# Loading x once, as rows, in a hybrid conv, attention and PEER block on eight cores: the key projections take their x from TensorE transposes

## The chip, the cores and the metric

One Trainium2 chip, the program on 8 of its cores. Each core has TensorE (PE), VectorE (DVE), ScalarE (ACT), GpSimd (POOL) and SyncE (SP, which only issues transfers), an SBUF and a PSUM of 8 banks, and 16 DMA engines that bring data from HBM. Metric: device microseconds of the slowest core, median of several runs.

## The reference, cut to what matters

One decoder layer on 512 tokens of width 1024, float32:

```python
h, bg, cg, q, k, v, gates = split(x @ w_in)             # widths 1024 x 6, then 2048
y_conv = bg * causal_conv3(cg * h)
q, k   = partial_rope(q), partial_rope(k)               # first 16 of 64 dims of each half head
a      = softmax(q1 k1) - lam * softmax(q2 k2)          # 8 heads, causal
y_attn = rmsnorm(a @ v, subln_g) * (1 - lam_init)
m      = sig(g_A) * (y_conv @ w_conv_out) + sig(g_B) * (y_attn @ w_attn_out)
x = layernorm(ALPHA * x + m @ w_o)
x = layernorm(ALPHA * x + PEER(x))
# PEER: 8 heads x 16 experts per token out of 16384; each expert is a row of u_tab and a row of v_tab (1024 wide)
```

## The kernel before, in words

Each core owns 64 tokens; the keys and what attention reads of x it computes for all 512. There is no traffic between cores.

**Weights as panels.** The launch code cuts all weights, and x, into 112 panels of [128, 1024] float32 (0.524 MB) in the order of `ORDER` (L69). SyncE loads them in pairs into a ring of 24 slots (`Ring`, L146): pair n goes to slots 2n and 2n + 1 modulo 24, and from the 13th pair on it waits until `used` has reached 2 (n - 12) + 2 (L164). `used` is counted up by TensorE when it is done with a panel (L188, L403, L489). The first six panels are loaded one by one, with a semaphore each (`EARLY`, L75). Between the pairs SyncE issues a few small tensors (`others`, L383); before the loads of `w_o` comes `load_keys` (L1009), which waits for all eight products of the attention (`ax_done`).

**x is loaded twice.** `x` (4 panels right behind `k0`) holds x transposed, [feature, token], for the keys. `x_rows` (4 panels behind `c`) holds x as rows, [token, feature], for the products of the attention probabilities with x (L562 to L570), which stand in for the values.

**The start.** Keys are made in three TensorE passes of numbers split into a high and a low part: hi x hi, lo x hi, hi x lo. ScalarE copies each panel of x to `x_hi` (L679) and each key panel to `wk_hi` (L646); VectorE subtracts to `x_lo` (L774), GpSimd to `wk_lo` (L404). Key block 0 (`key(0)`, L446) follows the panels of x as they land: its 24 matmuls of 512 tokens are sorted by panel. Small matmuls on zeros (`keep_clock`, L476) fill the idle time of TensorE. Keys 1 to 3, the queries of the own tokens, keys 4 and 5 follow; behind two thirds of key 5 the queries are transposed (`turn_queries`), for which VectorE has to have made the sine tables (L753 to L761, once x_lo is complete), rotated keys 0 to 3 (L793 to L804) and rotated the queries (L812 to L815).

**The rest in order on TensorE.** scores 0, 1; `b`; keys 6, 7; `h`, `c` (L478 to L493); the gates; products of probabilities and x (L568, 96 matmuls); values (L585); `conv_out`, `attn_out`, `w_o` (L184); the first layer norm; then PEER: queries from `pq01` and `pq23` (L184), scores, and on VectorE the choice of the 16 best of each fold (`pick`, L1199). GpSimd then gathers 64 times 128 rows of `u_tab` and 64 times of `v_tab` (L1053) into the same ring, 8 in flight; VectorE makes dot products of the first (L1255), TensorE sums the second (L1129). The slots of the first 24 gathers are those of the last 24 panels.

## Time and profile before

| | us |
|---|---|
| median of 3 runs (lowest, highest) | 416.34 (411.75, 442.48) |
| the profiled execution | 415.22 |
| its span on the slowest core, core 6 | 413.4 |
| spans of cores 0 to 7 | 408.7, 412.2, 411.8, 403.7, 406.0, 410.3, 413.4, 411.2 |
| busy on core 6: PE, DVE, ACT, POOL | 282.3, 209.4, 64.7, 173.2 |
| mean granted TensorE clock, share of full | 0.844 to 0.857 |

The profile is that of one execution. Times in rows are from the start of the core's span; L numbers are lines of the kernel; a row says which engine did what, from which tiles into which, how often, and what ended the idle time before it. PEld are TensorE's weight loads.

### The profile page before, as it was taken

The page shows a single profiled execution, that of the slowest core. Times are in us where ns is not written, and L with a number is a line of the kernel's source. Part 1 is how long each engine was busy: PE and PEld are TensorE (multiplying, and loading weights), DVE is VectorE, ACT ScalarE, POOL GpSimd, SP SyncE. Part 2 cuts the span into 40 slices and gives each one's busy share as a digit, 9 for nine tenths or more (in the row PEclk, how much of TensorE's full clock was granted, in tenths as well). Part 3 has the DMA queues.
Part 4 walks back from the last instruction along what each step waited for, and adds up shares of the span by engine and source line. Part 5 has one row for each costly group of instructions (what it writes and reads, how often), then busy time and mean ns, then how long its engine had stood idle before and what let it go on. Part 6 is the DMA issues. An engine that isn't in the chain of part 4 may idle for free.

```text
span 413.4 us, 4446 instructions; the slowest of 8 cores (403.7 to 413.4 us)
## 1 busy us (share of the span) xinstructions
PE 282.3 (68%) x1660; PEld 157.2 (38%) x1660; DVE 209.4 (51%) x484; ACT 64.7 (16%) x108; POOL 173.2 (42%) x152
## 2 busy tenths in 40 slices
PE   7999989899999999985681096708540076300764
PEld 5685736422348875543340052404210032100431
DVE  1798997516310321237079985778037810387103
ACT  3433033152311220111023110010000000000100
POOL 3281340072000000005656877766467755576710
PEclk9999999999999999999685575957985579855698
DMA  7999999999999999998999999999999999999991
GB/s 163 319 332 339 331 329 336 341 335 332 299 276 344 334 301 315 350 364 268 289 331 321 323 295 322 312 331 321 318 322 323 328 317 321 317 326 326 310 328 48
DMA packets 29359, 128.53 MB, mean 311 GB/s; under 512 B 4097, under 2 KB 4745, under 8 KB 22554
## 3 DMA queue, kind: packets, MB, share of 16 engines
q0 software_dynamic: 18656, 67.15, 50.5%
q1 hardware_dynamic: 10384, 60.90, 44.8%
q10 hardware_dynamic: 298, 0.20, 0.3%
q8 instruction: 13, 0.21, 0.2%
q14 instruction: 8, 0.07, 0.1%
HBM read 127.98 MB, written 0.26 MB: 310 GB/s over the span
## 4 chain that ended last, share of the span: by engine, by line
DMA 36%; PE 32%; DVE 18%; issue 11%; POOL 2%; ACT 1%; SPq 0%; DVEq 0%; POOLq 0%
DMA ring<-in_v_tab,expert 18%; DMA ring<-in_u_tab,expert 9%; DMA ring<-in_panels 9%; PE proj L184 7%; PE scores L1129 6%; PE scores L568 5%; DVE ring L1255 4%; PE proj L487 4%; PE scores L462 3%; POOL ring L1053 2%; PE turn L493 2%; PE proj L585 2%; PE turn L283 1%; DVE kT L804 1%; DVE k_partner L799 1%
## 5 line engine op out<-in xcount | busy, mean ns | idle before, releaser
L1129 PE MATMUL scores<-ring,diagonal 128*64 128x256 f32 x512 | 82.0, 448 | 107.1 <-DVE diagonal L1266 83.8
L1053 POOL DMA_INDIRECT ring<-in_u_tab,expert x64 | 65.6, 1025 | 129.4 <-DVE expert L1240 94.3
L1255 DVE SCALAR_TENSOR_TENSOR ring<-ring,x_both 128x1024 f32<-128x1024 f32 x64 | 77.2, 1225 | 63.9 <-DMA ring<-in_u_tab,expert 61.8
L1129 PEld LDWEIGHTS scores<-ring,diagonal 128*64 128x64 f32 x512 | 41.3, 158 | 148.2 <-DVE diagonal L1266 86.0
L1053 POOL DMA_INDIRECT ring<-in_v_tab,expert x64 | 72.8, 1137 | 33.6 <-issue 16.8
L404 POOL TENSOR_TENSOR wk_lo<-ring,wk_hi 128x1024 fp32r<-128x1024 f32 x8 | 20.8, 2611 | 35.0 <-ACT wk_hi L646 34.9
L184 PE MATMUL proj<-ring,own 128*64 128x512 f32 x128 | 28.3, 595 | 0.0
L184 PE MATMUL proj<-ring,x1T 128*64 128x256 f32 x128 | 19.0, 452 | 6.6 <-DMA ring<-in_panels 6.3
L1181 ACT ACTIVATE weight<-dots 128x16 f32<-128x16 f32 x4 | 0.9, 216 | 136.3 <-DVE ring L1255 136.3
L415 POOL TENSOR_TENSOR rows_lo<-ring,rows_hi 128x1024 fp32r<-128x1024 f32 x4 | 9.5, 2397 | 23.9 <-ACT rows_hi L672 23.9
L487 PE MATMUL proj<-ring,own 128*64 128x512 f32 x64 | 15.5, 604 | 1.2 <-issue 1.2
L184 PEld LDWEIGHTS proj<-ring,x1T 128*64 128x64 f32 x128 | 10.3, 161 | 14.5 <-DMA ring<-in_panels 8.6
L184 PEld LDWEIGHTS proj<-ring,own 128*64 128x64 f32 x128 | 8.8, 137 | 17.5 <-issue 17.5
L462 PE MATMUL scores<-x_hi,wk_hi 128*128 128x512 f32 x48 | 12.9, 401 | 1.8 <-ACT x_hi L679 1.8
L462 PE MATMUL scores<-x_hi,wk_lo 128*128 128x512 f32 x48 | 12.6, 394 | 0.0
L462 PE MATMUL scores<-x_lo,wk_hi 128*128 128x512 f32 x48 | 12.6, 394 | 0.1
L232 DVE BATCH_NORM_STATS2 ln_stats<-scores 128x6 f32<-128x256 f32 x2 | 0.9, 432 | 23.0 <-PE scores L1129 23.0
L914 DVE TENSOR_TENSOR conv<-zT,conv_w 128x512 f32<-128x512 f32 x2 | 1.4, 692 | 19.1 <-ACT zT L729 19.0
L774 DVE TENSOR_TENSOR x_lo<-ring,x_hi 128x1024 fp32r<-128x1024 f32 x4 | 5.9, 1494 | 10.1 <-ACT x_hi L679 10.1
L462 PEld LDWEIGHTS scores<-x_hi,wk_hi 128*128 128x128 f32 x48 | 8.6, 188 | 5.3 <-issue 1.6
L646 ACT ACTIVATE wk_hi<-ring 128x1024 fp32r<-128x1024 f32 x8 | 8.4, 1056 | 12.8 <-DMA ring<-in_panels 11.0
L804 DVE TENSOR_TENSOR kT<-kT,k_partner 128x512 f32<-128x512 f32 x8 | 9.7, 1216 | 0.3
(237 smaller groups left out, 392.7 us busy)
## 6 DMA issues: line engine op xcount, KB each, us to landing
ring<-in_panels SPq DMA_DIRECT2D x53, 1024.0 KB, 23.1
ring<-in_panels SPq DMA_DIRECT2D x6, 512.0 KB, 10.3
ring<-in_u_tab,expert POOLq DMA_INDIRECT x64
ring<-in_v_tab,expert POOLq DMA_INDIRECT x64
sub_keys<-in_sub_keys_columns SPq DMA_DIRECT2D x1, 768.0 KB, 26.4
own<-in_own_columns SPq DMA_DIRECT2D x1, 256.0 KB, 17.4
mask<-in_mask SPq DMA_DIRECT2D x1, 256.0 KB, 28.0
x<-in_own_rows SPq DMA_DIRECT2D x1, 256.0 KB, 26.7
```

The lines of the kernel that those rows point to most:

```text
L184: last = self.nc.tensor.matmul(out[OWN * half:OWN * half + OWN], left(c), panel[:, HALF * half + columns.start:HALF * half + columns.stop] ...
L404: self.nc.gpsimd.tensor_tensor(self.wk_lo[:, head % 2], ring.panel(pool, FIRST[f"k{head}"]), self.wk_hi[:, head % 2].bitcast(F32), ALU.sub ...
L415: self.nc.gpsimd.tensor_tensor(self.rows_lo[:, n], ring.panel(pool, FIRST["x_rows"] + n), self.rows_hi[:, n].bitcast(F32), ALU.subtract).t ...
L462: last = nc.tensor.matmul(out, by[:, P * c:P * c + P], x[:, c], start=(at == 0), stop=(at == len(order) - 1))
L487: nc.tensor.matmul(own[OWN * half:OWN * half + OWN], self.own[:, k + odd], panels[odd][:, HALF * half:HALF * half + HALF], start=(k + odd ...
L493: last = nc.tensor.matmul(halo[TILE * tile:TILE * tile + TILE], self.halo_tile[:, k + odd], panels[odd][:, HALF * half:HALF * half + HALF] ...
L568: last = nc.tensor.matmul(scores[:, c % 4], rows[:, tile, P * c:P * c + P], probs[:, tile], start=(n == 0), stop=(n == len(passes) - 1))
L646: nc.scalar.activation(self.wk_hi[:, head % 2], panel, ACT.Copy).then_inc(self.wk_hi_taken, 1)
L804: v_.tensor_tensor(self.kT[:, slot], self.kT[:, slot], self.k_partner[:], ALU.add).then_inc(self.k_ready, 1)
L1053: self.nc.gpsimd.indirect_dma_start(self.shared.ring.rows[:, self.slot(n)], None, self.a[("u_tab", "v_tab")[table]][0], bass.IndirectOffse ...
L1129: last = nc.tensor.matmul(self.sums[OWN * half:OWN * half + OWN, part], self.diagonal[:, fold % 2, k], rows[:, first:first + HALF // 2], s ...
L1255: v_.scalar_tensor_tensor(rows, rows, 1.0, self.x1_both[:], ALU.mult, ALU.mult, accum_out=self.dots[:, fold, k:k + 1]).then_inc(self.dotte ...
```

## The change

x is loaded once, as rows. The four panels `x_rows` are now first in `ORDER` (108 panels in all); they stay in slots 0 to 3 until the gates' bias, as before, releases four panels (`ring.used`, TT). Until then the other panels rotate through 20 slots. A pair takes the slots of the pair that is released in its turn (`PAIR_SLOT`), and it waits for the same count of `used` as a pair of its number did.

The first six transfers are x_rows 0, k0, x_rows 1 to 3, k1. The identity, formerly among SyncE's loads ahead of `b`, is now the first transfer of ScalarE's queue, ahead of the positions and lambdas. TensorE transposes each panel of rows (8 times 128x128) into two PSUM banks, in turn the score banks 2 and 3 and the two `proj` banks; ScalarE and VectorE take x_hi and x_lo from there, 128 tokens of all features at a time. Key block 0 is computed in two parts of 256 tokens, 24 matmuls each; the transposes of panel 2 stand behind the first eight matmuls of the first part, and the first transposes stand ahead of the spread of the positions. The first fill is 12 matmuls in place of 8.

```diff
--- before.py
+++ after.py
@@ -66,18 +66,25 @@
-ORDER = (["k0"] + ["x"] * TT + ["k1", "k2", "k3"] + ["q"] * DT + ["k4", "k5"] + ["b"] * DT + ["k6", "k7"] + ["h"] * DT + ["c"] * DT
-         + ["x_rows"] * TT + ["conv_gate"] * DT + ["attn_gate"] * DT + [f"v{h}" for h in range(HEADS)]
+ORDER = (["x_rows"] * TT + ["k0", "k1", "k2", "k3"] + ["q"] * DT + ["k4", "k5"] + ["b"] * DT + ["k6", "k7"] + ["h"] * DT + ["c"] * DT
+         + ["conv_gate"] * DT + ["attn_gate"] * DT + [f"v{h}" for h in range(HEADS)]
          + ["conv_out"] * DT + ["attn_out"] * DT + ["w_o"] * DT + ["pq01"] * DT + ["pq23"] * DT)
 PANELS = len(ORDER)
 FIRST = {name: ORDER.index(name) for name in ORDER}
 KEY_SLOTS = 6
-EARLY = 1 + TT + 1
+EARLY = TT + 2
+EARLY_ORDER = (0, FIRST["k0"], 1, 2, 3, FIRST["k1"])
 WO_CHUNKS = (0, 1, 4, 5, 2, 3, 6, 7)
 X1_HALVES = (WO_CHUNKS[:DT // 2], WO_CHUNKS[DT // 2:])
-DONE = {name: PANELS - ORDER[::-1].index(name) for name in ORDER}
-DONE["k0"] = DONE["x"]
+RELEASED = [n for n in range(TT, FIRST["conv_gate"])] + list(range(TT)) + list(range(FIRST["conv_gate"], PANELS))
+DONE = {name: RELEASED.index(PANELS - 1 - ORDER[::-1].index(name)) + 1 for name in ORDER}
+
+
+PAIR_SLOT = list(range(PAIR_SLOTS))
+for released in RELEASED[:PANELS - SLOTS:2]:
+    PAIR_SLOT.append(PAIR_SLOT[released // 2])
+PAIR_LOADS = [PAIR_SLOT[:pair + 1].count(slot) - (2 * slot < EARLY) for pair, slot in enumerate(PAIR_SLOT)]
 BLOCKS = ["q", "k4", "k5", "b", "h", "c", "conv_gate", "attn_gate", "o",
@@ -154,25 +161,23 @@
         self.early = [ctx.enter_context(nc.semaphore(f"panel{n}_loaded")) for n in range(EARLY)]
         self.used = ctx.enter_context(nc.semaphore("panels_used"))
+    def load_early(self, sp, n):
+        sp.dma_start(self.rows[:, n], self.panels[n // 2][:, n % 2]).then_inc(self.early[n], 16)
+
     def load(self, sp, pair):
-        s = pair % PAIR_SLOTS
-        if 2 * pair < EARLY:
-            for n in range(2):
-                sp.dma_start(self.rows[:, 2 * s + n], self.panels[pair][:, n]).then_inc(self.early[2 * pair + n], 16)
-            return
+        s = PAIR_SLOT[pair]
         if pair >= PAIR_SLOTS:
             sp.wait_ge(self.used, 2 * (pair - PAIR_SLOTS) + 2)
         sp.dma_start(self.rows[:, 2 * s:2 * s + 2], self.panels[pair]).then_inc(self.loaded[s], 16)
     def panel(self, engine, n):
+        slot = PAIR_SLOT[n // 2]
         if n < EARLY:
             engine.wait_ge(self.early[n], 16)
         else:
-
-            slot, loads = n % SLOTS, n // SLOTS + 1
-            engine.wait_ge(self.loaded[slot // 2], 16 * (loads - 1 if slot < EARLY else loads))
-        return self.rows[:, n % SLOTS]
+            engine.wait_ge(self.loaded[slot], 16 * PAIR_LOADS[n // 2])
+        return self.rows[:, 2 * slot + n % 2]
     def folded(self, pe, out, left, first, release=True, columns=slice(0, HALF), chunks=range(DT), begin=True):
@@ -364,7 +369,6 @@
             sp.dma_start(self.own[:], a["own_columns"]).then_inc(self.own_loaded, 16)
         def softmax_own():
-            sp.dma_start(self.shared.identity[:], a["identity"]).then_inc(self.identity_loaded, 16)
             sp.dma_start(self.mask[:], a["mask"]).then_inc(self.mask_loaded, 16)
         def conv_own():
@@ -382,7 +386,9 @@
         others = {FIRST["q"] // 2: own_columns, FIRST["b"] // 2: softmax_own,
                   FIRST["h"] // 2: conv_own, FIRST["attn_out"] // 2: residual, FIRST["w_o"] // 2: lambda: load_keys(sp),
                   FIRST["pq23"] // 2: lambda: load_more_keys(sp)}
-        for pair in range(PANELS // 2):
+        for n in EARLY_ORDER:
+            ring.load_early(sp, n)
+        for pair in range(EARLY // 2, PANELS // 2):
             if pair in others:
                 others[pair]()
             ring.load(sp, pair)
@@ -391,6 +397,11 @@
         return self.shared.proj[f"k{head}"] if head in (4, 5) else self.shared.scores[:, head % 6]
+
+    def x_bank(self, n):
+
+        banks = self.shared.proj.banks[:, 0:2] if n % 2 else self.shared.scores[:, 2:4]
+        return banks.rearrange("p b n -> p (b n)").rearrange("p (c n) -> p c n", c=DT)
     def pool(self, pool):
@@ -431,7 +442,6 @@
         def turn_queries():
             pe.wait_ge(self.q_ready, 1)
             pe.wait_ge(self.lam_ready, 1)
-            pe.wait_ge(self.identity_loaded, 16)
             shared.turn_rows(nc, pe, "q", lambda j: self.q_rows[:, 2 * j:2 * j + 2].rearrange("p a n -> p (a n)"))
         def key(head, between={}):
@@ -446,21 +456,42 @@
             passes = ((high, self.x_hi), (low, self.x_hi), (high, self.x_lo))
             order = [(c, n) for n in (0, 2, 1) for c in range(DT)]
-            if head == 0:
-                order.sort(key=lambda cn: (cn[0] // 2 + (cn[1] > 0), cn[1] == 0, cn[1], cn[0]))
             pe.wait_ge(self.wk_hi_taken, head + 1)
             for at, (c, n) in enumerate(order):
                 if at in between:
                     between[at]()
                 if n == 1:
                     pe.wait_ge(self.wk_lo_taken, head + 1)
-                if head == 0 and n == 0:
-                    pe.wait_ge(self.x_hi_taken, c // 2 + 1)
-                if head == 0 and n == 2:
-                    pe.wait_ge(self.x_lo_taken, c // 2 + 1)
                 by, x = passes[n]
                 last = nc.tensor.matmul(out, by[:, P * c:P * c + P], x[:, c], start=(at == 0), stop=(at == len(order) - 1))
-            last.then_inc(ring.used, 1 + TT if head == 0 else 1)
+            last.then_inc(ring.used, 1)
+
+        def turn_x(n):
+
+            panel = ring.panel(pe, FIRST["x_rows"] + n)
+            if n >= 2:
+                pe.wait_ge(self.x_lo_taken, n - 1)
+            for c in range(DT):
+                last = nc.tensor.transpose(self.x_bank(n)[:, c], panel[:, P * c:P * c + P], shared.identity[:])
+            last.then_inc(self.x_turned, 1)
+
+        def first_key(part, between={}):
+
+            tokens = slice(2 * P * part, 2 * P * part + 2 * P)
+            high, low = (by[:, 0] for by in (self.wk_hi, self.wk_lo))
+            pe.wait_ge(self.wk_hi_taken, 1)
+            pe.wait_ge(self.x_hi_taken, 2 * part + 2)
+            for n, (by, x) in enumerate(((high, self.x_hi), (low, self.x_hi), (high, self.x_lo))):
+                if n in between:
+                    between[n]()
+                if n == 1:
+                    pe.wait_ge(self.wk_lo_taken, 1)
+                elif n == 2:
+                    pe.wait_ge(self.x_lo_taken, 2 * part + 2)
+                for c in range(DT):
+                    last = nc.tensor.matmul(self.key_bank(0)[:, tokens], by[:, P * c:P * c + P], x[:, c, tokens],
+                                            start=(n == 0 and c == 0), stop=(n == 2 and c == DT - 1))
+            return last
         def own_block(name, left, biased=False):
             ring.folded(pe, proj[name] if biased else proj.wait_free(pe, name), left, FIRST[name], begin=not biased)
@@ -520,14 +551,21 @@
         pe.wait_ge(self.qT_clear, 1)
         idle = self.qT[:, 0:2].rearrange("p a n -> p (a n)")
-        keep_clock(turn["q"], idle, 8)
+
+        def fill(count):
+            keep_clock(scores[:, 1], idle, count)
+
+        fill(12)
+        pe.wait_ge(self.identity_loaded, 16)
+        turn_x(0)
         spread_positions()
-        keep_clock(scores[:, 3], idle, 3)
-
-        def fill():
-            keep_clock(scores[:, 3], idle, 1)
-
-        key(0, {2: fill, 4: fill, 14: spread_lambdas})
+        fill(4)
+        turn_x(1)
+        fill(3)
+        first_key(0, {1: lambda: turn_x(2), 2: spread_lambdas})
+        turn_x(3)
+        fill(2)
+        first_key(1).then_inc(ring.used, 1)
         for head in range(1, 4):
             key(head)
         pe.wait_ge(self.own_loaded, 16)
@@ -671,13 +709,15 @@
             panel = ring.panel(act, FIRST["x_rows"] + n)
             nc.scalar.activation(self.rows_hi[:, n], panel, ACT.Copy).then_inc(self.rows_hi_taken, 1)
+        act.dma_start(self.shared.identity[:], self.a["identity"]).then_inc(self.identity_loaded, 16)
         act.dma_start(self.position, self.a["positions"]).then_inc(self.position_loaded, 16)
         for n, name in enumerate(("lambda_q1", "lambda_k1", "lambda_q2", "lambda_k2")):
             act.dma_start(self.lam_row[:, HD * n:HD * n + HD], self.a[name]).then_inc(self.lam_loaded, 16)
-        wk_high(0)
         for n in range(TT):
-            nc.scalar.activation(self.x_hi[:, 2 * n:2 * n + 2].rearrange("p a n -> p (a n)"),
-                                 ring.panel(act, FIRST["x"] + n), ACT.Copy).then_inc(self.x_hi_taken, 1)
+            act.wait_ge(self.x_turned, n + 1)
+            nc.scalar.activation(self.x_hi[:, :, P * n:P * n + P], self.x_bank(n), ACT.Copy).then_inc(self.x_hi_taken, 1)
+            if n == 0:
+                wk_high(0)
         for head in range(1, 4):
             wk_high(head)
@@ -770,9 +810,8 @@
         v_.tensor_copy(self.position_row, self.position).then_inc(self.position_cast, 1)
         for n in range(TT):
             dve.wait_ge(self.x_hi_taken, n + 1)
-            at = (slice(None), slice(2 * n, 2 * n + 2))
-            v_.tensor_tensor(self.x_lo[at].rearrange("p a n -> p (a n)"), ring.panel(dve, FIRST["x"] + n),
-                             self.x_hi[at].rearrange("p a n -> p (a n)").bitcast(F32), ALU.subtract) \
+            tokens = slice(P * n, P * n + P)
+            v_.tensor_tensor(self.x_lo[:, :, tokens], self.x_bank(n), self.x_hi[:, :, tokens].bitcast(F32), ALU.subtract) \
                 .then_inc(self.x_lo_taken, 1)
         dve.wait_ge(self.tables_loaded, 48)
         dve.wait_ge(self.rows_spread, 1)
@@ -1000,7 +1039,8 @@
     def slot(self, n):
-        return (PANELS + n) % SLOTS
+        panel = PANELS - SLOTS + n % SLOTS
+        return 2 * PAIR_SLOT[panel // 2] + panel % 2
     def scored(self, fold):
```

(The names of the semaphores, with one more, `x_turned`, are left out.)

## Rows read from the trace of the kernel before

**Rows 1.** The page: span, bytes, the panels' queue.

```profile
span 413.4 us, 4446 instructions; the slowest of 8 cores (403.7 to 413.4 us)
...
DMA packets 29359, 128.53 MB, mean 311 GB/s; under 512 B 4097, under 2 KB 4745, under 8 KB 22554
...
q1 hardware_dynamic: 10384, 60.90, 44.8%
```

**Rows 2.** Stretches of core 6: busy us (instructions) by engine, clock, DMA share, GB/s.

```profile
0.00:78.00 78.00, 72.33 (x314) 47.86 (x314) 57.69 (x95) 23.56 (x32) 25.41 (x20) 1.00 0.96 309
...
0.00:144.00 144.00, 137.75 (x650) 79.10 (x652) 77.92 (x135) 41.26 (x62) 34.87 (x24) 1.00 0.98 315
...
0.00:190.00 190.00, 181.53 (x1046) 106.62 (x1048) 92.51 (x185) 49.27 (x78) 35.50 (x25) 1.00 0.97 318
190.00:400.00 210.00, 93.90 (x568) 47.41 (x564) 113.70 (x292) 15.12 (x30) 137.73 (x128) 0.71 0.99 317
```

**Rows 3.** The chain that ended last, in order of time: start us, us, what.

```profile
53.98 0.66 PE turn L283 x4
...
158.38 23.48 DMA ring<-in_panels
```

**Rows 4.** Timeline of SyncE, which issues the panels.

```profile
143.62 0.33 SPq L1013 DMA_DIRECT2D sub_keys<-in_sub_keys_columns  x1
```

**Rows 5.** Timeline of core 6, start: start us, us, engine, line, what [idle before <-releaser].

```profile
11.17 1.06 ACT L679 ACTIVATE x_hi<-ring 128x1024 fp32r<-128x1024 f32 x1 [0.90 <-DMA ring<-in_panels]
...
17.44 1.23 DVE L774 TENSOR_TENSOR x_lo<-ring,x_hi 128x1024 fp32r<-128x1024 f32 x1 [1.92 <-ACT x_hi L679]
...
19.34 2.11 PE L462 MATMUL scores<-x_hi,wk_hi 128*128 128x512 f32 x8
```

**Rows 6.** The same of core 0.

```profile
10.09 2.12 ACT L679 ACTIVATE x_hi<-ring 128x1024 fp32r<-128x1024 f32 x2 [0.97 <-DMA ring<-in_panels]
...
14.42 1.23 DVE L774 TENSOR_TENSOR x_lo<-ring,x_hi 128x1024 fp32r<-128x1024 f32 x1 [0.63 <-ACT x_hi L679]
...
17.09 1.98 PE L462 MATMUL scores<-x_hi,wk_hi 128*128 128x512 f32 x8
...
49.80 0.66 PE L283 MATMUL turn<-identity,q_rows 128*128 128x128 f32 x4
```

**Rows 7.** Groups by line and form, core 6: form xcount | busy us, mean ns | idle before.

```profile
L462 PE MATMUL scores<-x_hi,wk_hi 128*128 128x512 f32 x48 | 12.9, 401 | 1.8 <-ACT x_hi L679 1.8
...
L1104 PE MATMUL scores<-identity,x1T 128*128 128x128 f32 x8 | 1.1, 280 | 0.0
...
L462 PEld LDWEIGHTS scores<-x_hi,wk_hi 128*128 128x128 f32 x48 | 8.6, 188 | 5.3 <-issue 1.6 <-ACT x_hi L679 0.9 <-DVE stat L823 0.8
...
L725 ACT ACTIVATE axT<-scores 128x512 f32<-128x512 f32 x8 | 4.8, 600 | 18.0 <-PE scores L568 18.0
```

**Rows 8.** Timeline of core 6, end of the panels.

```profile
178.26 3.12 PE L184 MATMUL proj<-ring,x1T 128*64 128x256 f32 x24 [0.18 <-issue]
...
181.90 1.08 PE L184 MATMUL proj<-ring,x1T 128*64 128x256 f32 x8 [0.52 <-DMA ring<-in_panels]
...
189.38 1.02 POOL L1053 DMA_INDIRECT ring<-in_u_tab,expert  x1 [94.26 <-DVE expert L1240]
```

**Rows 9.** Timeline of core 1 at both places.

```profile
12.66 1.06 ACT L679 ACTIVATE x_hi<-ring 128x1024 fp32r<-128x1024 f32 x1 [2.14 <-DMA ring<-in_panels]
...
54.96 0.66 PE L283 MATMUL turn<-identity,q_rows 128*128 128x128 f32 x4
...
179.32 3.67 PE L184 MATMUL proj<-ring,x1T 128*64 128x256 f32 x32 [0.18 <-issue]
...
189.37 1.02 POOL L1053 DMA_INDIRECT ring<-in_u_tab,expert  x1 [93.70 <-DVE expert L1240]
```

**Rows 10.** Span and clock of a core.

```profile
core 1: 412.2 us, clock 0.845
```

**Rows 11.** DMA issues: KB each, median us from issue to landing.

```profile
subln<-in_subln_g ACTq DMA_DIRECT2D x1, 64.0 KB, 11.4
```

More of the change, by code:

```diff
@@ L352, in __init__ @@
             nc, ctx, "tables_loaded position_loaded position_cast rows_spread lam_loaded choose_clear norm_rows_clear own_loaded identity_loaded mask_loaded conv_loaded gate_rows_loaded "
[L353 removed]
+            "subln_loaded x1_loaded wk_hi_taken wk_lo_taken x_turned x_hi_taken x_lo_taken early_read "
             "rows_hi_taken rows_lo_taken tables_ready sin_ready lam_ready lam_exp "
```

3 lines of the change are left out of this document (1 added, 2 removed).

## The prediction

> **What bounds the kernel now.** I read the page's totals and the stretches first [rows 1, 2]: 128.53 MB in 413.4 us, and the share of time in which the DMA engines serve is 0.96 to 0.99 in every long stretch. Bytes look like the bound, and the change takes bytes away. The chain of waits says where they bind [rows 3]. It falls in three stages. (a) To 54 us: landing of x, then the split of x, the tables and the rotation of keys and queries on VectorE, until the queries can be transposed. (b) From 54 to 158 us the chain runs almost wholly through TensorE, which is busy for 137.8 of the first 144 us [rows 2]. (c) A panel issued at 158.38 lands 23.5 us later and releases the last matmuls of `pq01`; soon the first gather starts (189.38 [rows 8]), and from there it is gathers: 317 GB/s at a share of 0.99 from 190 to 400 us [rows 2].
>
> So the question is whether the last gather lands earlier, which is whether the first one starts earlier and what else is still in the queues then. 64 + 64 gathers of 128 rows of 4 KB are 67.1 MB, 212 us at 317 GB/s; the change doesn't touch them. From first gather to end it is 224.0 us on core 6 (413.4 - 189.38) and 222.8 on core 1 (412.2 - 189.37) [rows 1, 8 to 10].
>
> **The bytes.** Four panels of 0.524 MB go: 2.10 MB of the 128.53 [rows 1]. At 317 GB/s that is 6.6 us, the most this part can give. How much is real depends on two places.
>
> First, SyncE is held before its loads of the sub-keys until the attention products are done, at 143.62 us [rows 4]. By then it has issued 88 panels (46.1 MB) and some 0.9 MB of small tensors, 47.1 MB. Landed by 144 us: 144 x 315 GB/s = 45.4 MB [rows 2]. So 1.7 MB, 5.4 us, were still in flight. With 2.1 MB less, the queue is just empty there: 1.7 MB of the saving carries over, 0.4 MB becomes an idle queue. The names of the panels at the hold are the same: from `conv_gate` on, the ring waits for the same matmul as before for each panel, since number and count of releases both fall by four.
>
> Second, who waits for it? On core 6 the `pq01` matmuls wait for landings twice; all 32 take 183.0 - 178.26 = 4.7 us where core 1, whose panels were there, takes 3.67 [rows 8, 9]. Gain 1.1 us there, nothing on core 1. The panels of `pq23` are late too, but only folds 1 to 3 need them, and the first 24 gathers (12.6 MB, 40 us) need nothing of theirs but slots: hidden. Left is what the panels take from the first gathers. Landed by 190: 190 x 318 = 60.4 of 60.9 MB of the panel queue [rows 1, 2]. The remaining 0.5 MB are 1.6 us; those that lag sit on a few DMA engines, and a gather needs all 16. I take 1 us (bounds 0 and 3). All this gives 2.1 us on core 6 and 1 us on core 1; the other 4 to 5 us end in idle queues, because TensorE's chain of stage (b) sets when the gathers start.
>
> **The ring with 20 slots.** Until x_rows are released, a panel waits for a release four panels later. Pair 13 (`k6`, `k7`) is issued at the end of key 3 where before it was at key 0's. Between the end of `b` and of key 7 (78 us) 46 may be queued, and 78 x 309 = 24.1 MB, less 0.6 of others, are 45 [rows 2]. So the queue is down to one panel at 78 us, and to about three until 105. That costs transfer time, but TensorE needs the 29th panel then, not the 47th; and stage (b)'s idle queue at 144 takes up the loss. I put 0; bounds 0 and 2 us.
>
> **The start.** Before, four panels of x come transposed and are split when they land; key 0 follows each. Now they land as rows, each needs 8 transposes, a split out of PSUM, and key 0 has two parts of 24 matmuls over 256 tokens. Durations [rows 7], where no core is named: 8 transposes 1.09 us (L1104, the same form). The split on ScalarE: 1.06 us for 1024 columns out of SBUF [rows 5]; 2 x 0.60 = 1.2 for two of 512 out of PSUM; I take 1.1. On VectorE 1.23 us, as L774 before [rows 5]. Matmuls of 512 columns start every 0.226 us: eight take 1.98 on core 0 [rows 6], less 0.40 of the last, over 7. At 256 columns, half, 0.113, gives 2.7 us for 24. The other end is that nothing is saved and the spacing stays 0.226, 5.4 us. I take 2.7: in the transposes a load of 128x128 with 128 columns repeats every 0.12 (1.09 less 0.28, over 7).
>
> The TensorE page of the Trainium skill ("TensorE: Matmul & The Clock Gate", The mechanism) says that a weight load overlaps running matmuls only when its row group differs. All 24 use the full array, so load and stream would add: 0.113 plus the 0.188 of a load [rows 7] is 0.30 per matmul, 7.2 us per part. The trace disagrees at 512 columns, where load and stream fit in 0.226 together though they add up to more.
>
> On core 6, from the landing of x's second panel, 11.15 us (the split starts at 11.17 [rows 5]):
> - transposes 1.1, split 1.1: 13.35.
> - First part of key 0: 2.7, in it the transposes of panel 2 (1.1) and the lambdas' spread (0.6): 17.75.
> - Panel 3 has landed by 16.4 (its split ends just before VectorE's at 17.44), but its transposes queue behind: 1.1, split 1.1: 19.95.
> - Second part of key 0: 22.65. Before, key 1 starts at 19.34. TensorE is 3.3 us later.
> - VectorE's last x_lo ends at 21.2 instead of 18.67: 2.5 later.
>
> What follows until the queries are transposed is the same work: TensorE needs 32.7 us (core 0: 17.09 to 49.80 [rows 6]), VectorE's chain of tables and rotations 34.1 to 35.3 (core 0: from 14.42 + 1.23 to 49.8; core 6: from 17.44 + 1.23 to 53.98). So 22.65 + 32.7 = 55.35 and 21.2 + 34.3 = 55.5: core 6 goes from 53.98 to 55.5, **1.5 us later**. Core 1 has its second panel at 12.66 and comes to 57.0 instead of 54.96 [rows 9]: 2.0 later. Core 0 (10.09) goes from 49.80 to 54.4, 4.6 later, but it was 4.2 ahead of core 6. The early cores lose more, as the new order has a fixed length of 11.5 us behind the second panel.
>
> The identity now is awaited by the first transpose. It is issued first on ScalarE's queue, level with the first panel, and even the second panel of x lands only at 11.15. Against it: `subln`, also 64 KB on that queue, took 11.4 us among panels [rows 11], which would be 12.2 us, and then the second panel's transposes end at about 14.5, 2.3 us later. I take 0, as no other panel is queued ahead of it; bounds 0 and 2.3.
>
> **Sum.** Core 6: +1.5 - 1.1 - 1.0 = -0.6, span 412.8. Core 1: +2.0 - 0 - 1.0 = +1.0, 413.2. The slowest is then about 413.2, against 413.4. The profiled execution took 415.22 around that span, 1.8 more: 415.0. The median of the runs is 416.34, 1.1 above; half of that for the runs to come gives **415.5 us**. A measurement of this kernel tells about 2% (8.3 us) from no change.
>
> **Rivals.**
> A. Bytes are the bound throughout. Gathers then start as much earlier as the panels end, or the lagging DMA engines never run dry and keep their whole saving. For it: the shares [rows 2] and the 23.5 us of landing [rows 3]. Against: core 1's `pq01` ran without a wait [rows 9] and its gathers start no sooner than core 6's. The time is 415.2 - 6.6 = 408.6, less if the gathers mix better. "SBUF - State Buffer" of the Trainium skill (A bandwidth-pool intuition that's wrong) says that HBM is almost always the end-to-end bottleneck; by that rule this rival is right. Chance 0.17.
> B. Slower: the start's TensorE order decides. If matmuls of 256 columns keep the spacing of 0.226, each part costs 2.7 more and both lie on the path: +5.4, and stage (b) passes it on whole: 415.0 + 5.4 = 420.4; with the identity late as well, 422.7. It decides from a spacing of about 0.15. For it: a load takes 0.188, more than 0.113; against it: loads overlap. Chance 0.12. With load and stream fully in a row (0.30) each part costs 4.5 more: 415.0 + 9.0 = 424.0. Chance 0.03.
> C. The ring of 20 runs dry so far that TensorE waits for `h` or `c`: the panels wait 2 to 5 us, 418. Against: 18 panels of lead. Chance 0.05.
> D. The change does nothing measurable, my sum: 0.63.
>
> Own range of D: 411.5 to 419. With A's and B's times taken in: 408.5 to 421.5. Over 2% faster (under 408.0) needs A and more: 0.09. Over 2% slower (above 424.7) needs B at its worst with the identity or C beside it: 0.06. Within: 0.85.
>
> **What would show it.** After: the transposes of the queries at about 55 to 56 us on core 6 and all cores within 3 us of one another; key 0 in 24 matmuls of about 2.7 us; the first matmuls of `pq01` without a wait; no wait for `pq23` panels on any core; DMA share visibly under 1 near 140 to 150 and before 190 us; first gather at about 190. Wrong if the first gather starts before 186 us or after 194, if the gathers take less than 220 us from first to end, or if TensorE waits for panels between 56 and 158 us.

## The result, and the profile after

The changed kernel takes **418.06 us** (median of 6 runs); the kernel before, run beside it, 411.91 us. In some executions one die shows a lower clock than the other and is slower, and the ratio leaves these out: it is 1.0125 with an interval of [1.0074, 1.0175], from means of 417.7 and 412.6 us, so the change makes the kernel slower by 1.25%, about 5.1 us. That is inside the 2% called no change and inside the range (408.5 to 421.5), but its sign is measured. The forecast was 415.5 us and no measurable difference, worked from a profiled execution of 415.22 us.

The page of after: the bytes left as planned (128.53 to 126.44 MB, the panels' queue 60.90 to 58.74 MB [rows 1]), and the span is longer.

```profile
span 416.1 us, 4587 instructions; the slowest of 8 cores (410.6 to 416.1 us)
...
DMA  7999999689999979997999999999999999999991
...
DMA packets 29071, 126.44 MB, mean 304 GB/s; under 512 B 4065, under 2 KB 4713, under 8 KB 22522
...
q1 hardware_dynamic: 9952, 58.74, 43.2%
```

Timeline of TensorE, core 6, after (start us, us, engine, line, what, [idle before <-releaser]), which answers to [rows 5, 3]. Lines moved: L509 is a fill that keeps the clock up, L475 the new transposes of x, L492 key 0 in its two parts, L466 the keys (L462 before), L288 the transposes of the queries (L283 before).

```profile
1.47 7.80 PE L509 MATMUL scores<-qT 128*128 128x256 f32 x24 [1.47 <-DVE qT L805]
9.11 1.04 PE L475 MATMUL scores<-identity,ring 128*128 128x128 f32 x8
10.07 1.12 PE L435 MATMUL turn<-k_partner,ones 1*128 1x512 f32 x2
...
11.12 1.99 PE L509 MATMUL scores<-qT 128*128 128x256 f32 x8
...
12.95 1.04 PE L475 MATMUL proj<-identity,ring 128*128 128x128 f32 x8
...
15.20 1.18 PE L492 MATMUL scores<-x_hi,wk_hi 128*128 128x256 f32 x8
...
18.76 1.22 PE L492 MATMUL scores<-x_lo,wk_hi 128*128 128x256 f32 x8
...
19.82 1.03 PE L475 MATMUL proj<-identity,ring 128*128 128x128 f32 x8
20.69 1.03 PE L509 MATMUL scores<-qT 128*128 128x256 f32 x4
22.06 1.19 PE L492 MATMUL scores<-x_hi,wk_hi 128*128 128x256 f32 x8 [0.34 <-ACT x_hi L718]
...
25.00 2.00 PE L466 MATMUL scores<-x_hi,wk_hi 128*128 128x512 f32 x8
...
57.65 0.62 PE L288 MATMUL turn<-identity,q_rows 128*128 128x128 f32 x4
```

Read the last column first. Behind the first fill and up to key 1 there is one wait, 0.34 us for ScalarE's split of the last panel; none is for a panel of x. The rest of the start is TensorE's own queue: 12 fills, recorded as 24 matmuls, take 7.80 us, and the first transposes can't begin before. Between them and the transposes of x's second panel stand the positions' spread and 4 more fills: 12.95 - 9.11 = 3.84 us, and on cores 0 and 1 it is 3.94 and 3.84. No core waits for a panel of x. Key 1 starts at 25.00 instead of 19.34 us [rows 5], the queries are transposed at 57.65 instead of 53.98 [rows 3].

The same core's timeline, all engines, at the end of the panels, for [rows 8], and two lines of the cores' spans, for [rows 10]:

```profile
181.95 3.67 PE L189 MATMUL proj<-ring,x1T 128*64 128x256 f32 x32 [0.19 <-issue]
...
192.01 1.02 POOL L1093 DMA_INDIRECT ring<-in_u_tab,expert  x1 [98.85 <-DVE expert L1280]
```

```profile
core 1: 410.7 us, clock 0.850
...
core 6: 416.1 us, clock 0.848
```

`pq01` runs its 32 matmuls in one piece of 3.67 us, without the wait of before. The first gather starts at 192.01 instead of 189.38 us, and from there to the end it is 224.1 us, before 224.0.

Stretches of core 6 of after (columns of [rows 2]):

```profile
78.00:90.00 12.00, 10.80 (x60) 4.32 (x62) 7.12 (x7) 4.87 (x6) 7.27 (x3) 1.00 0.58 203
136.00:146.00 10.00, 10.00 (x50) 8.35 (x49) 3.52 (x6) 2.00 (x5) 0.00 (x0) 1.00 1.00 346
146.00:150.00 4.00, 4.00 (x58) 3.53 (x58) 0.00 (x0) 0.60 (x1) 0.00 (x0) 1.00 0.80 294
150.00:158.00 8.00, 8.00 (x100) 5.54 (x98) 2.44 (x5) 2.18 (x3) 0.00 (x0) 1.00 0.82 243
```

and of before:

```profile
78.00:90.00 12.00, 11.42 (x64) 2.66 (x64) 3.60 (x7) 4.08 (x5) 4.34 (x2) 1.00 1.00 337
146.00:150.00 4.00, 4.00 (x78) 4.00 (x76) 0.00 (x0) 0.00 (x0) 0.00 (x0) 1.00 0.98 351
150.00:158.00 8.00, 8.00 (x50) 3.19 (x48) 2.94 (x5) 2.77 (x4) 0.00 (x0) 1.00 0.96 268
```

The last two columns are the DMA share and GB/s. In three of these stretches the transfers idle where they were at 0.96 to 1.00 before: the saved bytes have become idle time. TensorE (first figure behind the length) is busy throughout from 136 us on, and for 10.80 of the 12 us of the first stretch, at a granted clock of 1.00, full speed (2.4 GHz); its idle time there is no wait for a panel.

Over the eight cores, from their timelines: the queries are transposed at 56.7 to 58.3 us, mean 57.4 (before 49.8 to 55.0, mean 52.5); the first gather starts at 191.7 on the mean (before 187.7).

The spread that is left comes from the first fill alone: the first transposes start at 8.2 to 9.8 us on the eight cores with no wait, and from there every core takes the same time to the queries, within 0.2 us.

### The profile page after: what moved, and what is told of

Its sections match the earlier page's. It is cut to its first block, busy times and chain, and to the rows that moved or that the text cites. A ratio compares the mean times of both kernels' runs of the same rounds, so it can differ in the third digit from the quotient of the medians.

```text
span 416.1 us, 4587 instructions; the slowest of 8 cores (410.6 to 416.1 us)
## 1 busy us (share of the span) xinstructions
PE 289.9 (70%) x1732; PEld 166.1 (40%) x1732; DVE 208.9 (50%) x484; ACT 64.0 (15%) x108; POOL 173.8 (42%) x152
## 2 busy tenths in 40 slices
DMA packets 29071, 126.44 MB, mean 304 GB/s; under 512 B 4065, under 2 KB 4713, under 8 KB 22522
## 3 DMA queue, kind: packets, MB, share of 16 engines
q1 hardware_dynamic: 9952, 58.74, 43.2%
## 4 chain that ended last, share of the span: by engine, by line
PE 43%; DMA 34%; issue 11%; POOL 8%; DVE 2%; ACT 1%; another core or an unknown queue 0%; POOLq 0%; DVEq 0%
DMA ring<-in_v_tab,expert 19%; DMA ring<-in_u_tab,expert 15%; PE proj L189 11%; POOL ring L1093 8%; PE scores L466 7%; PE scores L606 5%; PE proj L518 4%; PE proj L466 3%; PE scores L509 3%; PE turn L524 2%; PE proj L623 2%; PE scores L189 2%; PE scores L492 2%; PE turn L288 1%; PE scores L540 1%
## 5 line engine op out<-in xcount | busy, mean ns | idle before, releaser
L1169 PEld LDWEIGHTS scores<-ring,diagonal 128*64 128x64 f32 x512 | 40.0, 157 | 144.8 <-DVE diagonal L1306 82.0
L1093 POOL DMA_INDIRECT ring<-in_v_tab,expert x64 | 73.1, 1142 | 32.7 <-issue 21.2
L189 PE MATMUL proj<-ring,x1T 128*64 128x256 f32 x128 | 16.4, 400 | 2.3 <-issue 2.2
L426 POOL TENSOR_TENSOR rows_lo<-ring,rows_hi 128x1024 fp32r<-128x1024 f32 x4 | 10.4, 2642 | 17.4 <-ACT rows_hi L710 17.4
L509 PE MATMUL scores<-qT 128*128 128x256 f32 x42 | 12.3, 451 | 1.5 <-DVE qT L805 1.5
L843 DVE TENSOR_TENSOR kT<-kT,k_partner 128x512 f32<-128x512 f32 x8 | 11.8, 1479 | 0.3
L509 PEld LDWEIGHTS scores<-qT 128*128 128x128 f32 x42 | 9.3, 231 | 3.8 <-DVE qT L805 1.5
L1126 PE MATMUL scores<-sub_keys,pqT 128*64 128x128 f32 x32 | 4.0, 396 | 9.1 <-issue 5.5
L466 PE MATMUL scores<-x_hi,wk_hi 128*128 128x512 f32 x40 | 10.1, 396 | 0.0
L466 PE MATMUL scores<-x_hi,wk_lo 128*128 128x512 f32 x40 | 9.9, 389 | 0.0
L466 PE MATMUL scores<-x_lo,wk_hi 128*128 128x512 f32 x40 | 9.9, 389 | 0.0
## 6 DMA issues: line engine op xcount, KB each, us to landing
own<-in_own_columns SPq DMA_DIRECT2D x1, 256.0 KB, 14.2
```

Of the source, the lines that this page charges most:

```text
L189: last = self.nc.tensor.matmul(out[OWN * half:OWN * half + OWN], left(c), panel[:, HALF * half + columns.start:HALF * half + columns.stop] ...
L426: self.nc.gpsimd.tensor_tensor(self.rows_lo[:, n], ring.panel(pool, FIRST["x_rows"] + n), self.rows_hi[:, n].bitcast(F32), ALU.subtract).t ...
L466: last = nc.tensor.matmul(out, by[:, P * c:P * c + P], x[:, c], start=(at == 0), stop=(at == len(order) - 1))
L509: nc.tensor.matmul(out[:, 0:2 * P], operand[:, 0:P], operand, start=True, stop=True)
L843: v_.tensor_tensor(self.kT[:, slot], self.kT[:, slot], self.k_partner[:], ALU.add).then_inc(self.k_ready, 1)
L1093: self.nc.gpsimd.indirect_dma_start(self.shared.ring.rows[:, self.slot(n)], None, self.a[("u_tab", "v_tab")[table]][0], bass.IndirectOffse ...
```

## The experiments

The measure used throughout is the mean over the cores of two marks in the profiled execution (the transposes of the queries, the first gather), and the ratio to the kernel before on the same chip. A fill is one count of `fill(n)`, two records in the trace.

**1. The bytes alone.** The changed kernel with the start of before: x's one copy is loaded transposed, key 0 is one block. It leaves out the rows of x: the attention products read the transposed panels, with the same number and shapes of instructions.

```
-        fill(12)
-        pe.wait_ge(self.identity_loaded, 16)
-        turn_x(0)
...
+        key(0, {2: fill, 4: fill, 14: spread_lambdas})
```

> One part alone: before's start (x transposed in HBM, split as it lands, key 0 behind it), with the change's 108 panels, pinned slots and ring of 20. It leaves out that the attention products get x as rows: they are given the transposed panels, with the same shapes and times. Theory 1 (the start is the whole loss, the saved bytes end in idle queues): first gather at most 1.1 us earlier than before, 0 to 2 us faster than before. Rival (bytes are the bound): 6 to 7 us faster. Rival (the ring of 20 costs): slower than before by 1 us or more, with TensorE waiting for panels between 56 and 158 us.

Measured: 410.70 us, ratio 1.0005 [0.9962, 1.0048]. Queries at 51.0, first gather at 185.4. Stretch of its core 6:

```profile
136.00:146.00 10.00, 10.00 (x127) 9.03 (x127) 0.00 (x0) 1.20 (x2) 0.00 (x0) 1.00 0.71 206
...
180.00:188.00 8.00, 8.00 (x76) 5.53 (x78) 6.99 (x39) 1.47 (x3) 2.51 (x3) 1.00 0.68 219
```

With 2.1 MB less and the ring of 20 slots, the time stays, and the transfers idle for 2.9 and 2.6 us in these two stretches while TensorE has 10 of 10 and 8 of 8 us. The first gather is 2.3 us earlier than in the profile of before, where at most 1.1 was expected, but 1.5 of that is already there at the queries, from the landings at the start; from the queries to the first gather it is 134.3 instead of 135.2 us, so 0.8 us. Only bytes and ring together are measured: their sum is nothing, within 1.8 us by the interval. That neither hides behind the other is read from the trace, in which TensorE waits for no panel on any core up to 200 us.

**2. The start alone.** The bytes of before, with the change's start: rows of x first, then x again, as a second copy.

```
-ORDER = (["x_rows"] * TT + ["k0", "k1", "k2", "k3"] + ["q"] * DT + ["k4", "k5"] + ["b"] * DT + ["k6", "k7"] + ["h"] * DT + ["c"] * DT
-         + ["conv_gate"] * DT + ["attn_gate"] * DT + [f"v{h}" for h in range(HEADS)]
+ORDER = (["x"] * TT + ["k0", "k1", "k2", "k3"] + ["q"] * DT + ["k4", "k5"] + ["b"] * DT + ["k6", "k7"] + ["h"] * DT + ["c"] * DT
+         + ["x_rows"] * TT + ["conv_gate"] * DT + ["attn_gate"] * DT + [f"v{h}" for h in range(HEADS)]
```

> The other part alone: the change's start (rows, 8 transposes a panel, split out of PSUM, key 0 in two parts, identity on ScalarE's queue), with x_rows loaded a second time where before loads them and before's ring of 24. Theory 1: as slow as the changed kernel or up to 2 us slower, 5 to 8 us slower than before; queries transposed at about 57 us on every core. Rival (the bytes or the ring make the loss): 0 to 2 us slower than before.

Measured: 416.13 us, 1.0121 [1.0078, 1.0164]; queries at 57.7, first gather 192.1. With the bytes and the ring of before, the start alone carries the whole loss.

**3. Fewer fills.** 9, 1 and 2 instead of 12, 4 and 3 in front of key 0.

```
-        fill(12)
+        fill(9)
...
-        fill(4)
+        fill(1)
...
-        fill(3)
+        fill(2)
```

> The change with fewer filling matmuls: 9, 1 and 2 in place of 12, 4 and 3. Theory 2 (the fills, 0.6 us each at first and 0.25 later, hold up the transposes of the first two panels, which have landed): transposes of the second panel start 1.5 to 2 us earlier, at the landing, on cores 5 and 6 and about 2.4 earlier where it lands before 10.5 us; 1.5 to 2.5 us faster than the change. Rival (landings set that time anyway): no change, within 0.5 us.

(The 0.25 us in this expectation is one of a fill's two records.) Timeline of TensorE, core 6:

```profile
7.61 1.04 PE L475 MATMUL scores<-identity,ring 128*128 128x128 f32 x8
...
10.79 1.09 PE L475 MATMUL proj<-identity,ring 128*128 128x128 f32 x8 [0.46 <-DMA ring<-in_panels]
...
22.89 1.32 PE L466 MATMUL scores<-x_hi,wk_hi 128*128 128x512 f32 x5
```

Only now does the second panel's landing show as a wait, 0.46 us here and 0.54 to 1.73 us on three more cores. It lands at 10.8; had it done so in the changed kernel's execution too, it lay there for 2.2 us. Key 1 is 2.1 us earlier on this core (22.89 for 25.00), and on the mean over the cores the queries are 1.7 (55.6) and the first gather 1.7 (190.0). The granted clock stays 1.00 to 190 us on this core, but not on core 5, where the wait is longest; its timeline, and its stretch behind the wait:

```profile
11.42 1.97 PE L475 MATMUL proj<-identity,ring 128*128 128x128 f32 x8 [1.73 <-DMA ring<-in_panels]
```

```profile
12.00:14.00 2.00, 2.00 (x9) 1.86 (x8) 0.00 (x0) 0.57 (x1) 0.46 (x1) 0.50 1.00 311
```

The clock is granted at 0.50 (1.2 GHz) from 12 to 14 us, the eight transposes take 1.97 instead of 1.04 us, and the third panel's come 4.4 us behind the second's, where the others need 3.3. So the fills cost time where data has landed, and save some where it hasn't. The time, 414.44 us, is 1.0117 [1.0040, 1.0194]: the marks moved as expected, the time not clearly, so dose and answer were repeated in more rounds below.

**4. The last panel's transposes ahead of the third pass of key 0.**

```
-        first_key(0, {1: lambda: turn_x(2), 2: spread_lambdas})
-        turn_x(3)
+        first_key(0, {1: lambda: turn_x(2), 2: last_turn})
```

(with the fills of experiment 3; `last_turn` is `turn_x(3)`, then `spread_lambdas()`)

> As e3_light_fills, and the transposes of panel 3 stand ahead of the third pass of key 0's first part, where they stood behind it. Theory 1 (TensorE's order at the start passes on whole): key 1 starts 1.0 to 1.3 us earlier than in e3_light_fills, the queries are transposed as much earlier, total 1 to 1.3 us less; together 2.5 to 4 us faster than the change. Rival (VectorE's tables set it, not TensorE): less than 0.5 us from e3_light_fills.

Timeline of TensorE, core 6:

```profile
12.84 1.09 PE L475 MATMUL proj<-identity,ring 128*128 128x128 f32 x8 [1.89 <-DMA ring<-in_panels]
...
24.36 2.00 PE L466 MATMUL scores<-x_hi,wk_hi 128*128 128x512 f32 x8
```

Measured: 414.09 us, 1.0093 [1.0050, 1.0136]; queries at 56.0, no earlier than in experiment 3. The split of the last panel does come sooner (5.1 us behind that of the second panel instead of 6.9), but from the second panel's transposes to key 1 that gives 0.6 us (11.5 instead of 12.1) where 1.0 to 1.3 was expected. In this execution several second panels landed late, and on cores 2 and 7 the granted clock fell to 0.50 from 12 to 14 us behind that wait, which took it back. Undecided alone.

**5. More fills.** `fill(4)` ahead of the second panel's transposes becomes `fill(8)`.

```
-        fill(4)
+        fill(8)
```

> The change with 8 filling matmuls in place of 4 between the positions' spread and the transposes of the second panel: 4 more at 0.5 us (in the profile of the change 4 of them take 1.99 us). Theory 2 (TensorE's queue at the start passes on one to one to the end): transposes of the second panel 2.0 us later on every core, total 2.0 us more than the change. Rival (slack further on takes it up): 0 to 0.5 us more.

Timeline of TensorE, core 6:

```profile
10.22 3.72 PE L509 MATMUL scores<-qT 128*128 128x256 f32 x16
13.77 1.04 PE L475 MATMUL proj<-identity,ring 128*128 128x128 f32 x8
```

From the first transposes to the second it is 5.6 us instead of 3.8, on every core. This core shows only 0.8 us of it (13.77 for 12.95), because its first fill happened to be 0.9 us shorter than in the changed kernel's profile (6.89 for 7.80). On the mean over the cores the second transposes are 1.5 us later (14.2 for 12.6), where 2.0 was expected; the queries are at 58.9 (+1.5), the first gather at 193.2 (+1.5). What is put between the first transposes and the second comes out at the gathers one to one. The time is 417.18 us, 1.0212 [1.0134, 1.0289].

**6. The shortest order found.** Experiment 4, and the positions' spread ahead of the first transposes (fills of 5, 2, 3, 2), no fill ahead of the second part.

```
+        fill(5)
+        spread_positions()
+        fill(2)
...
+        fill(3)
...
-        fill(2)
         first_key(1).then_inc(ring.used, 1)
```

> As e4_turns_ahead, without the fill ahead of key 0's second part, and with the spread of the positions ahead of the first transposes, in the time in which TensorE only fills. Theory: key 1 starts 0.7 to 1.2 us earlier after the landing of the second panel than in e4_turns_ahead; 0.5 to 1.5 us faster than it; still 0 to 2 us slower than before, since 32 transposes (4.2 us of TensorE) stay in a stretch that TensorE sets. Rival (with the start mended, the saved bytes show): 1 to 3 us faster than before.

Timeline of TensorE, cores 0 and 1:

```profile
7.85 1.04 PE L475 MATMUL scores<-identity,ring 128*128 128x128 f32 x8
...
10.02 1.04 PE L475 MATMUL proj<-identity,ring 128*128 128x128 f32 x8
```

```profile
9.90 1.91 PE L475 MATMUL scores<-identity,ring 128*128 128x128 f32 x8
11.61 2.62 PE L509 MATMUL scores<-qT 128*128 128x256 f32 x6
14.07 1.04 PE L475 MATMUL proj<-identity,ring 128*128 128x128 f32 x8
```

414.16 us, 1.0107 [1.0074, 1.0141]; queries at 53.3 to 58.2, mean 55.9. The cores spread by 5 us as in the kernel before, from two causes. Cores 2, 4 and 7 wait 1.2 to 1.6 us for the second panel, and core 7 for the third. Cores 1, 3 and 5 wait for no panel: everything on TensorE takes them about twice as long up to some 13 us (8 transposes 1.91 us for 1.04), though the granted clock reads 1.00 there, and their key 1 is 4 us behind core 0's. Why these three, no run shows. What the order gives on some cores is lost on the others.

**7. No transposes.** Experiment 3 with x loaded already transposed by 128 tokens, split straight out of SBUF; the rest of the start is the change's. It leaves out the rows of x, as experiment 1 does.

```
-            for c in range(DT):
-                last = nc.tensor.transpose(self.x_bank(n)[:, c], panel[:, P * c:P * c + P], shared.identity[:])
-            last.then_inc(self.x_turned, 1)
+            pe.sem_inc(self.x_turned, 1)
```

> As e3_light_fills, without the 32 transposes: the panels hold x transposed, 128 tokens each, and ScalarE and VectorE split them out of SBUF; key 0 stays in two parts. It leaves out that the attention products get x as rows. Theory (the transposes on TensorE and the step through PSUM are what the start costs, not the two parts): 2 to 3.5 us faster than e3_light_fills, and within 1 us of before. Rival (the two parts with 48 matmuls of 256 tokens cost it): less than 1 us faster than e3_light_fills.

Timeline of TensorE, core 6:

```profile
8.79 1.56 PE L505 MATMUL scores<-qT 128*128 128x256 f32 x6
10.24 1.18 PE L488 MATMUL scores<-x_hi,wk_hi 128*128 128x256 f32 x8
...
17.86 2.00 PE L466 MATMUL scores<-x_hi,wk_hi 128*128 128x512 f32 x8
```

Key 1 starts at 17.86 against 22.89 in experiment 3: without the 32 transposes (4.2 us), and the turn through PSUM between them and key 0, TensorE is 5.0 us ahead on this core, with no wait left in it. On the mean over cores the queries come at 53.6 instead of 55.6, since every other core waits for landings, and on cores 0, 1, 2, 4 and 5 the granted clock then falls as well. Timeline and a stretch of core 1:

```profile
14.15 2.05 PE L505 MATMUL scores<-qT 128*128 128x256 f32 x4 [5.19 <-DMA ring<-in_panels]
```

```profile
14.00:17.00 3.00, 2.85 (x9) 2.53 (x10) 1.87 (x2) 2.47 (x3) 0.00 (x0) 0.50 1.01 369
```

So the 2.0 us of the mean is what is left of taking the transposes out once landings and clock have had their part. The time is 412.75 us, 1.0065 [1.0029, 1.0102]: by the ratios 2.1 us faster than experiment 3, as expected, but 2.7 us slower than before, where at most 1 was expected.

**8. Bytes the other way.** The kernel before with four spare panels that nobody reads, +2.1 MB, ahead of `conv_gate`.

```
-         + ["x_rows"] * TT + ["conv_gate"] * DT + ["attn_gate"] * DT + [f"v{h}" for h in range(HEADS)]
+         + ["x_rows"] * TT + ["spare"] * TT + ["conv_gate"] * DT + ["attn_gate"] * DT + [f"v{h}" for h in range(HEADS)]
```

> The kernel before with four more panels (2.1 MB, read by nobody) loaded behind x_rows. Theory 1 (before's queue has no idle time up to the last panel of pq01, so removed bytes fall into idle time but added ones do not): TensorE waits for the panels of pq01, 3 to 6.6 us slower than before. Rival A (bytes count at the full rate both ways): 6 to 7 us slower. Rival (there is slack both ways): 0 to 1 us slower.

Timeline of TensorE, core 6:

```profile
116.81 1.94 PE L184 MATMUL proj<-ring,own 128*64 128x512 f32 x8 [1.09 <-DMA ring<-in_panels]
...
165.78 1.08 PE L184 MATMUL scores<-ring,mergedT 128*64 128x256 f32 x8 [1.07 <-DMA ring<-in_panels]
...
171.47 2.81 PE L184 MATMUL scores<-ring,mergedT 128*64 128x256 f32 x24 [1.50 <-DMA ring<-in_panels]
...
183.15 1.08 PE L184 MATMUL proj<-ring,x1T 128*64 128x256 f32 x8 [0.60 <-DMA ring<-in_panels]
```

413.75 us, 1.0086 [1.0052, 1.0120]: 3.5 us slower. The start is as before (queries at 50.7), and TensorE now waits for panels near 116 us (six of the cores) and late in the stage, so the gathers start at 188.7, 138.0 us behind the queries instead of 135.2. Two megabytes more cost 3.5 us, two less give nothing: the kernel before sits about where its transfers keep up with its TensorE work.

**9 to 12. The dose again, five rounds on one chip.** The changed kernel, experiments 3, 5 and 6 once more, unchanged.

> The changed kernel once more, on the same chip as the next three, so that they can be compared. 5 to 6 us slower than before (ratio 1.012 to 1.015).

> e3_light_fills again. In its first profile the first gathers start 1.7 us earlier than in the change (mean over the cores, 190.0 against 191.7). If the start passes on one to one: 1.2 to 2.2 us faster than e9_change. Rival (landings and gathers scatter more than that, the fills cost nothing in the total): within 0.5 us.

> e5_more_fills again: its first gathers start at 193.2 in the mean, 1.5 us later than in the change, but its total was not clearly longer on another chip. One to one: 1.0 to 2.0 us slower than e9_change. Rival: within 0.5 us.

> e6_short_start again: first gathers at 190.2 in the mean. One to one: 1.0 to 2.0 us faster than e9_change, as fast as e10_light_fills within 0.7 us, and 3 to 4 us slower than before.

| kernel | median us | ratio to before | queries | first gather |
|---|---|---|---|---|
| before | 419.71 | 1 | | |
| the change | 426.55 | 1.0173 [1.0141, 1.0205] | 61.4 | 202.1 |
| fewer fills | 425.54 | 1.0131 [1.0106, 1.0155] | 59.6 | 200.5 |
| more fills | 428.72 | 1.0203 [1.0178, 1.0228] | 63.1 | 203.5 |
| shortest order | 425.74 | 1.0136 [1.0101, 1.0171] | 59.2 | 199.5 |

The dose shows: more fills +2.2 us on the change by the medians and +1.3 by the ratios, fewer -1.0 and -1.8, and the marks follow (+1.7 and -1.8 us for the queries). The intervals of more and of fewer fills are apart; that of the change overlaps with both. The shortest order gives no more than fewer fills, though 3 to 4 us over before was expected of it and it is 1.36%, 5.7 us; the change itself costs more here than expected (1.0173 where 1.012 to 1.015 was given). This chip is slower as a whole; its stretches, core 6 of the change, say where:

```profile
0.00:30.00 30.00, 28.19 (x151) 23.63 (x152) 13.88 (x18) 8.34 (x8) 9.53 (x10) 1.00 0.92 264
30.00:60.00 30.00, 30.00 (x115) 20.07 (x114) 25.38 (x46) 6.30 (x8) 9.55 (x8) 0.82 1.00 337
60.00:190.00 130.00, 128.53 (x763) 69.87 (x762) 45.94 (x93) 31.08 (x55) 15.61 (x6) 0.95 0.89 293
```

The granted clock is 0.82 from 30 to 60 us though TensorE is busy for 30.00 of 30 us; in the changed kernel's first profile it is 1.00 from the start to 190 us. This is no change between the two levels of 1.2 and 2.4 GHz: in 30 to 57 us it reads 0.81 in every stretch, and the groups of eight key matmuls start every 2.10 us, one like the other, instead of every 1.81. No variant beats the kernel before on any chip.

## Why the prediction was off

Its view of the whole held. That the saved bytes end in idle queues because TensorE's chain of stage (b) sets when the gathers start is what experiment 1 shows, and rival A (408.6 us) is out: the shares of 0.96 to 0.99 [rows 2] said that the transfers were busy, not that anything waited for them. The rule of "SBUF - State Buffer" of the Trainium skill (A bandwidth-pool intuition that's wrong) that HBM is almost always the end-to-end bottleneck doesn't describe this stage: 2.1 MB less made 1.0005. It comes nearer in the other direction, where 2.1 MB more made 1.0086.

What failed is **the start**, in two of its steps.

*The chain's first step.* I began the path on core 6 at the landing of x's second panel, 11.15 us, and put transposes and split behind it: ready at 13.35. The diff's own fills were not in the sum, nor was the positions' spread between the first two sets of transposes. They are what sets the time: the transposes start at 12.95, the split ends at 15.05. The start was put down as +1.5 us on core 6, and was +3.7. The rest of the chain against its terms, all on core 6:

| step of the prediction | predicted us | after us |
|---|---|---|
| end of the second panel's split | 13.35 | 15.05 |
| from there to the end of part 1 (with the third panel's transposes and the lambdas) | 4.4 | 4.8 |
| transposes and split of the last panel | 2.2 | 2.2 |
| part 2, 24 matmuls of 256 tokens | 2.7 | 2.9 |
| key 1 to the queries' transposes | 32.7 | 32.65 |
| queries transposed | 55.5 | 57.65 |

(The first five rows of the prediction add up to 55.35; it took 55.5, from VectorE's side.) The first row's 1.7 us is most of the 2.15 in the last. Experiments 3 and 5 show it from both sides: take fills away and the landing appears as a wait at 10.8; add four and all that follows is 1.5 us later on the mean over the cores. A part of the first row is how long the first fill happens to take, 6.9 to 7.8 us on cores 1 and 6.

*Which core the loss was taken on.* The prediction worked the shift on the slowest core of one execution, 1.5 us, and noted that the early cores lose more (core 0 +4.6). It then let the slowest core stand for the kernel. But which cores have their panels late changes from execution to execution. The same start has means of 52.5 (before), 51.0 and 50.7 us (experiments 1 and 8) for the queries: the profiled execution of before was its late one, and its 415.22 us stand above the 411.91 that the runs beside the change gave. The new order is fixed and holds all cores at 56.7 to 58.3, so I set against the median the mean shift, 57.4 - 52.5 = 4.9 us. With the waits for panels of `pq01` gone (before they stood on cores 0, 2, 4 and 6) the first gathers are 4.0 us later on the mean (191.7 - 187.7), and the time 5.1 us. In experiment 2 the cores' spans are 5.7 us longer on the mean of cores and runs and the time 5.0, which fits. It remains a reading: with the queries of experiments 1 or 8 as the base the mean shift is 6.3 to 6.6 us, more than the time shows, and there is one profile of each kernel.

So the base was off as well: 415.5 was built half on an execution and half on a median of three runs, both high. The sum closes so: from the profiled execution of before to that of after it is 2.7 us (415.22 to 417.88), and 415.22 lies 2.6 above the mean of 412.6. In the pair of profiles, the span of core 6 was forecast at 412.8 and is 416.1: 2.15 of these 3.3 us are the start, 1.1 the gathers' stretch below, the rest the wait of `pq01`.

The other steps:
- **From queries to `pq01`** nothing changed: core 6 takes 124.3 us from the transposes of the queries to the first matmuls of `pq01` before and after (178.26 - 53.98 [rows 8, 3], 181.95 - 57.65). Stage (b) passes a shift on whole, as rival B said of it.
- **The wait of `pq01`**, -1.1 us: came. It is 32 matmuls in 3.67 us.
- **Gathers spared by the panels' end**, -1 us: not seen. On core 6 the stretch from first gather to end is 224.1 us where 223.0 was taken. On the mean it is 221.7, before 222.0; in the experiments' profiles it scatters by 2 us and more, so 1 us can't be told apart. (The 0.5 MB under this term set the bytes of all queues against the panels' queue alone; the others hold some 0.5 MB, so about twice as much was left.)
- **The ring of 20**, 0: held. No wait of TensorE for a panel from 56 to 158 us. But the queue ran dry earlier than near 140: the share is 0.58 from 78 to 90 us, about 5 us of idle transfers, where the prediction had it down to one panel. Nobody waited.
- **The spacing of 256 tokens**: eight take 1.12 to 1.22 us, a distance of about 0.12, which is what rival B needed above 0.15. The rule of "TensorE: Matmul & The Clock Gate" of the Trainium skill (The mechanism), by which a load of the same row group would not overlap, would have made it 0.30; the trace disagrees at this size too. Rival B came out on its side of the range, slower, by another mechanism than its own: not the matmuls' spacing, but how many instructions stand in the queue.
- **The identity**: landed in time; the first transposes show no wait.
- **Shown right**: queries on all cores within 1.6 us (3 predicted), no wait for `pq01` or for the panels of stage (b), a DMA share under 1 from 146 to 158 us. **Shown wrong**: the queries at 57.65 where 55 to 56 was given, the first gather at 192.0 where about 190 was; the share is 1.01 from 180 to 190 us where it was to be under 1; core 5 waits 0.29 us for a panel of `pq23`; and cores 1 and 3 take 219.6 and 218.9 us from first gather to end, under the 220 named as a sign of being wrong (before, core 3 takes 216.8).

What stays open: how the loss divides between the 4.2 us of transposes and the order around them. Experiment 7 takes out the transposes and the way through PSUM together and gets 5.0 us on one core, 2.0 on the mean, with landings and a lower clock in that mean. And experiment 7, still 0.65% over the kernel before, has key 0 in two parts with its fills; a version with the old overlap of key 0 and the landings, and the transposes in TensorE's gaps, was not tried. Nor do marks and times agree to the last microsecond: experiments 1 and 2 differ by 6.7 us in the first gather and by 4.8 in the time (by the ratios). From first gather to end they take 221.2 and 219.4 us, which is within the scatter of that stretch.

## What to carry to other kernels

A DMA share near 1 doesn't say that bytes bound the time: find the engine in the chain of waits behind them, and ask whether it waits for landings at all; where it doesn't, removed bytes turn into idle queues, and here the same number of bytes added did cost. When work moves onto an engine that carries the chain, count every instruction that the new order puts in front of it, fillers for the clock too, and not only its data's arrival. But don't read from this that fillers are free to go: with fewer of them, cores whose data came late had their clock at 0.50 behind the wait. And if arrival times scatter over cores and executions, a fixed order behind all of them is better set against the mean core over several profiles than against the latest core of one.

## What the runs showed of the hardware, unexpected

- A fill (128x256 in f32, two records) took 0.65 us in the first burst on core 6 (7.80 for 12) and 0.57 on core 1 (6.88 for 12), but 0.46 to 0.52 later (3.72 for 8, 1.99 for 4, 1.03 for 2), at the same granted clock of 1.00. In experiment 6 the first five fills took 0.93 us each on core 1 (4.63 for 5). TensorE thus starts at about half speed, and when that ends differs by core and execution, at the latest near 13 us in experiment 6; the granted clock doesn't show it.
- One chip gave the kernel before 419.71 us where the others gave 410.6 to 411.9. With the granted clock of core 6 at 0.82 from 30 to 60 us and 0.95 from 60 to 190 us, the first gather of the changed kernel starts 10.4 us later on the mean (202.1 for 191.7). The change costs 1.73% there and 1.25% on the first chip, with intervals that overlap.
- A wait of TensorE early in the kernel can cost twice: behind waits of 1.73 us (experiment 3, core 5) and 5.19 us (experiment 7, core 1) the granted clock was 0.50, and 8 transposes took 1.97 us for 1.04. Behind 1.89 us (experiment 4, core 6) it stayed 1.00.
- Landings of the same first panels differ by over 2 us between executions: the second panel of x let the transposes start at 10.79 us on core 6 in experiment 3 and at 12.84 in experiment 4.
